# Each weight transfer of 1 MB reads two 512 KB blocks with 4 KB per partition, not one block with 8 KB

## The diff under test

The host lays out each half chunk (1 MB) as two blocks, each of 128 partitions with 4 KB: the first 4 KB of every partition lie together in memory, and then the second 4 KB of every partition. Before, the 8 KB of a partition lay together. The transfer stays one instruction of 1 MB with one semaphore; its pattern on the memory side now has two runs of 4 KB for each partition, 512 KB apart. The place of every element in SBUF is as before.

```diff
                 for i in range(2):
-                    sp.dma_start(ring[:, n % RING, UE * i:UE * i + UE], a["weights"][n, i]).then_inc(
-                        S("raw%d_%d" % (n % RING, i)), 16)
+                    sp.dma_start(ring[:, n % RING, UE * i:UE * i + UE].rearrange("p (b e) -> p b e", b=2),
+                                 a["weights"][n, i].rearrange("b p e -> p b e")).then_inc(S("raw%d_%d" % (n % RING, i)), 16)
...
             w = w.reshape(128, KD, 2, UNIT_COLS).transpose(0, 2, 1, 3)
-        return w.reshape(128, 2, UE).transpose(1, 0, 2)
+        return w.reshape(128, 2, 2, UE // 2).transpose(1, 2, 0, 3)
```

## What the kernel has to compute

```python
h = rms_norm(x, mix_norm_w)
proj = h @ w_in                                   # (256, 1024) @ (1024, 5640)
...
y = (jax.nn.sigmoid(ga + merge_b[0]) * (attn @ w_attn_branch)
     + jax.nn.sigmoid(gm + merge_b[1]) * (hm @ w_mlstm_branch))
x = x + y @ w_out
...
q = (hf @ w_query).reshape(T, PEER_HEADS, PEER_KEY_DIM)
...
u = w_down[ec]                                    # rows of the chosen experts
a = jax.nn.gelu(jnp.einsum('cd,chkd->chk', xc, u), approximate=False)
vv = w_up[ec]
return jnp.einsum('chk,chkd->cd', gc * a, vv)
```

## Where the time went without the edit

| | |
|---|---|
| time, median of 3 runs | 239.7 us (239.44 to 240.14) |
| profiled execution, its own time | 239.72 us |
| its span on the slowest core | 237.8 us (all cores: 235.6 to 237.8) |
| mean granted TensorE clock | 0.750 to 0.763 of full speed |
| busy: PE, DVE, ACT, POOL | 62%, 60%, 23%, 30% of the span |
| weight transfers | 38 of 1024.0 KB, median 20.0 us from issue to landing |
| expert transfers | 33 issues, median 25.0 us from issue to landing |

### One profiled run, no edit

How to read it: one execution, slowest core, us unless ns; L and a number is a source line. 1 busy time by engine, 2 the same in 40 slices (tenths; PEclk the granted TensorE clock), 3 DMA queues, 4 the chain that set the end, 5 groups by cost and what they waited for, 6 DMA issues and landing times.

```text
span 237.8 us, 4481 instructions; the slowest of 8 cores (235.6 to 237.8 us)
## 1 busy us (share of the span) xinstructions
PE 147.2 (62%) x1848; PEld 103.7 (44%) x1848; DVE 142.3 (60%) x343; ACT 55.9 (23%) x108; POOL 72.1 (30%) x62
## 2 busy tenths in 40 slices
PE   0579999599999986978756370055653333323323
PEld 0279999499789876836644050011110000000000
DVE  1735499999579645151269019888885556345543
ACT  2490615417820322170020030211110000000000
POOL 2069453453620000000226623035876416000000
PEclk9979999999999998699997766555555555555555
DMA  6999999999999999999999999999999999999950
GB/s 172 290 343 331 339 321 350 336 349 343 349 338 347 325 322 329 321 349 335 349 340 338 338 303 347 347 346 339 339 336 346 321 342 349 313 343 342 329 189 25
DMA packets 11387, 76.15 MB, mean 320 GB/s; under 512 B 1696, under 2 KB 1856, under 8 KB 2408
## 3 DMA queue, kind: packets, MB, share of 16 engines
q1 hardware_dynamic: 6616, 42.32, 53.0%
q0 software_dynamic: 4752, 33.56, 41.6%
HBM read 75.74 MB, written 0.13 MB: 319 GB/s over the span
## 4 chain that ended last, share of the span: by engine, by line
DMA 38%; PE 31%; DVE 15%; issue 9%; ACT 3%; POOL 1%; SPq 1%; DVEq 0%; ACTq 0%; POOLq 0%
DMA ring<-in_experts,vm 25%; PE kv L874 10%; DMA mkbuf<-in_keysT 9%; PE own L922 5%; PE kv L876 5%; DMA ring<-in_weights 4%; PE kv L922 4%; DVE ring L838 3%; DVE mkbuf L559 3%; DVE wlo L477 2%; PE kv L1105 1%; POOL ring L343 1%; ACT whi L388 1%; PE kv L1088 1%; ACT whi L367 1%
## 5 line engine op out<-in xcount | busy, mean ns | idle before, releaser
L1105 PE MATMUL kv<-ring,vm 128*32 128x256 f32 x256 | 34.6, 631 | 58.6 <-DVE vm L828 58.6
L838 DVE SCALAR_TENSOR_TENSOR ring<-ring,xT 128x1024 f32<-128x1024 f32 x32 | 39.1, 1223 | 22.1 <-DMA ring<-in_experts,vm 22.1
L343 POOL DMA_INDIRECT ring<-in_experts,vm x31 | 34.8, 1123 | 42.4 <-PE kv L1105 26.3
L1105 PEld LDWEIGHTS kv<-ring,vm 128*32 128x32 f32 x256 | 7.4, 140 | 85.2 <-issue 85.2
L293 POOL TENSOR_TENSOR wlo<-ring,whi 128x704 fp32r<-128x704 f32 x8 | 17.9, 2236 | 28.2 <-ACT whi L367 15.5
L922 PE MATMUL own<-ring,hbuf 128*32 128x128 f32 x512 | 19.9, 304 | 9.0 <-issue 8.8
L465 ACT ACTIVATE vm<-vm 128x1 f32<-128x1 f32 x32 | 6.5, 203 | 72.6 <-DVE ring L838 72.6
L922 PEld LDWEIGHTS own<-ring,hbuf 128*32 128x32 f32 x512 | 16.5, 122 | 10.5 <-issue 10.0
L477 DVE TENSOR_TENSOR wlo<-ring,whi 128x1344 fp32r<-128x1344 f32 x8 | 14.9, 1861 | 5.7 <-ACT whi L367 3.5
L329 POOL TENSOR_TENSOR xT<-hbuf,rb 128x256 f32<-128x256 f32 x4 | 2.8, 726 | 50.7 <-DVEq L734 50.7
L828 DVE TENSOR_SCALAR vm<-con,vm 128x32 f32<-128x32 f32 x32 | 12.5, 392 | 8.7 <-ACT vm L465 8.7
(11 more groups left out here) (225 smaller groups left out, 244.4 us busy)
## 6 DMA issues: line engine op xcount, KB each, us to landing
ring<-in_weights SPq DMA_DIRECT2D x38, 1024.0 KB, 20.0
xT<-in_xT SPq DMA_DIRECT2D x2, 512.0 KB, 5.0
mkbuf<-in_keysT SPq DMA_DIRECT2D x1, 1024.0 KB, 21.5
ring<-in_experts,vm POOLq DMA_INDIRECT x33, 25.0
out<-nat SPq DMA_DIRECT2D x1, 128.0 KB, 1.7
angles<-in_angles SPq DMA_DIRECT2D x2, 32.0 KB, 19.0
con<-in_con SPq DMA_DIRECT2D x1, 56.0 KB, 18.8
vec<-in_vec SPq DMA_DIRECT2D x1, 39.0 KB, 4.4
```

The costliest lines, as they stand in the source:

```text
L343: P.indirect_dma_start(gring[:, slot, :], None, a["experts"], bass.IndirectOffsetOnAxis(ap=expert[:, grp, k:k + 1], axis=0)).then_inc(S("r ...
L838: V.scalar_tensor_tensor(out=down, in0=down, scalar=1.0, in1=xrep, op0=ALU.mult, op1=ALU.mult, accum_out=dots[:, i:i + 1]).then_inc(S("dot ...
L1105: last = mm(acc[OWN * j:OWN * j + OWN, :], spread[:, i % 2, :], gring[:, slot, at:at + D // GH], start=False, stop=i == GATHERS - 1)
```

## On the chip

New time over old: 1.0106, so slower.

The kernel takes 242.67 us (median of 4 runs, 241.53 to 243.78) against 239.57 us before (239.31 to 240.14): a ratio of 1.0106 with a 95% interval of 1.0072 to 1.014, slower by some 2.5 us as the ratio has it and 3.1 us between the medians. The profiled execution took 242.44 us, with spans of 237.5 to 240.6 us on the cores.

What follows compares the result with a forecast made beforehand. The prediction took the kernel as bound by its DMA transfers, whose bytes stay; 239.7 us plus 0.3 us of packet cost that shows gave 240.0 us, range 238.6 to 243.6 us.

Steps and rivals of the forecast that it cites:

- the transfers set the end: Whole kernel: bound by its DMA transfers, 76.15 MB over 237.8 us set the end; the change removes no byte.
- the packets double and the bytes stay: The 38 weight transfers, 128 rows of 8 KB each: 4,864 packets become 9,728, with no byte removed.
- two packets of 4 KB take as long as one of 8 KB: Weight transfers: two 4 KB packets take the same 386 ns of their engine as one of 8 KB; weights' time stays.
- a tenth to a fifth of the packets' cost would show: Weight transfers: the shared memory side hides most of the packets' cost; 0.3 us or so is added to 239.7 us.
- The size of a packet's cost: Hardware queue: 21 us left over, spread over roughly 1,400 small packets and completions, are at most 15 ns each.
- the rival: Weight transfers: engines are the limit, each of 4,864 new packets costs 15 ns; 4.6 us more, 244.3 us; slower: chance 0.39.
- a later handover to the expert rows doesn't set the end: Last weights beside first expert rows: group 1's routing may move by some microseconds, but total bytes still set the end.
- The forecast's own mechanism: Weight transfers: packet costs mostly hidden behind the memory side shared by eight cores, so only 0.3 us or so shows.

## Review

### Why the prediction was right that transfers set the end, and wrong that a packet's cost is hidden

**The main cause.** The change reads the weights with twice as many packets for the same bytes, on DMA engines that are busy for 1.00 of the time while weights are loaded. Each packet costs its engine about 9 ns beside its bytes: the median is 309 ns for 8 KB, 159 ns for 4 KB, 84 ns for 2 KB. 4,864 more packets x 9 ns over 16 engines are 2.7 us, and the kernel became slower by 3.1 us between the medians (ratio 1.0106, interval 1.0072 to 1.014). With 4 KB packets that lie side by side in memory, and so without the distance of 512 KB, the kernel took 242.63 us against 240.04; with the distance but 8 KB packets 239.52 us; with 2 KB packets, 14,592 more than before, 249.41 us. The records tell how long a packet occupies its engine; whether the 9 ns arise in the engine or in what it waits for isn't separated.

**That the transfers set the end: right.** The DMA share is 1.00 while weights are loaded in both kernels, and the time lost there is still lost at the end: the landing of the bytes, as a mean over the eight cores, lags by 2.26 us when 38 of the 76 MB have landed and by 2.96 us at the end. Over the eight cores the engines' mean busy time in the two queues, worked out from the packets, rose from 225.3 to 227.9 us, by 2.6 us, and the mean span from 236.6 to 239.5 us, by 2.9 us.

**That the packets double and the bytes stay: right.** The hardware queue went from 6,616 to 11,480 packets with 42.32 MB in both.

**That two packets of 4 KB take as long as one of 8 KB, as the memory side hides what a packet costs: wrong.** This is the step that failed. The argument was that weights and scattered expert rows run at the same rate, so memory must set it, and a tenth to a fifth of the packets' cost would show, 0.3 us. Equal rates for equal packets can't tell the two limits apart: both queues had packets of 8 KB. What the records show is a sum. About 62% of the 8 KB packets take 311 ns or less, and the others are held up; the mean is 386.4 ns. With 4 KB packets it is 395.4 ns for the same bytes, with 2 KB packets 414.8 ns: plus 9.0 and 28.4 ns, where the medians rise by 9 and 27 ns. The time held up (mean less median, for 8 KB) was 77 and 74 ns in two kernels with 8 KB packets, 77 and 76 ns in two with 4 KB, and 79 ns with 2 KB, so nothing of the cost was swallowed that these runs could show. That 9.0 meets 9 so exactly is chance, as the two kernels with 8 KB packets differ by 3 ns. What holds the packets up wasn't tried.

The Trainium skill ("DMA: Bandwidth & Descriptors", section "Bandwidth", part "Where 436 GB/s comes from") puts the ceiling of the 16 engines' ports at about 435 GB/s, which divided by 16 is 27.2 GB/s, and the memory's share of a core at about 358 GB/s, the one that binds for transfers from memory. The trace agrees with the first: 4,096 bytes more take 309 - 159 = 150 ns, 27.3 GB/s. The rates lie below the second. A limit of the memory's bytes alone would have left the rate with weights at its 341 GB/s; it fell to 328 in the same stretch (30 to 60 us), so here the packets' own time counts below that figure.

**The size of a packet's cost: the estimate was too high, and was used only for the rival.** From the two queues' totals it was at most 15 ns, with 4.6 us for the change; the records give 9 ns and 2.7 us. That rival, the prediction's strongest way to a slower kernel, had the mechanism that the runs show. The 21 us that the estimate spread over some 1,400 packets belong on the slowest core to 1,624 packets shorter than 8 KB, and about half of them lie in 256 packets of 4 KB (mean 235 ns), which were held up longer than others; so they were not a cost per packet alone. The records of single packets, or the fastest transfers of each size, would have given 9 ns beforehand: the trace of the kernel before already holds packets of 4 KB (159 ns in the median) beside those of 8 KB.

**That a later handover to the expert rows doesn't set the end: right, with a small remainder.** On the slowest cores the first gather of expert rows was issued at 130.71 us, 125.49 before, and the last weight products ended some 5 us later. As a mean over the eight cores the first gather was issued at 129.6 us, 126.2 before, 3.4 us later, and the bytes at the end lag by 3.0 us. With the last four of the 19 weight chunks put back to 8 KB packets the kernel still took 242.62 us against 240.04, and so the handover isn't the cause. A remainder of 0.76 us is lost there, of which the packets' own cost is the smaller part. The engines' busy share from 120 to 150 us fell from 0.989 to 0.976, 0.4 us of idle time, but it was also 0.982 with 8 KB packets in two blocks, so for the change this is not clear of what runs scatter. With 2 KB packets it is clear: 0.937, or 1.6 us of idle time.

**The forecast as a whole.** It named 240.0 us with the likeliest outcome within 0.3%; 242.67 us lies in its range of 238.6 to 243.6 us, on the side that it held for a little less likely. The forecast's own mechanism gave 0.3 us, and 3.1 us were measured between the medians (2.5 us by the ratio); that the time still lies in the range is owed to the range's upper part, which made room for the rival's too high 4.6 us, and not to the forecast's working.

### What to carry to other kernels

Where the DMA engines are busy all the time, count packets as well as bytes: on this chip each one costs its engine about 9 ns, so the same bytes are about 2.3% dearer in rows of 4 KB than in rows of 8 KB (9 of 386 ns) and 7% in rows of 2 KB (28 of 386 ns). Whether the rows lay 256 bytes or 512 KB apart made no difference here (ratios of 1.0095 and 1.0106 to the kernel before, with intervals that overlap). A busy share of 1.00 doesn't show such a loss; compare GB/s stretch by stretch, and the time at which so many bytes have landed. Don't take the gain upward from this rule: rows of 16 KB in transfers of 2 MB were slower by 0.6%, and the cause of that stays open.

### What was not expected of the hardware

- The cost of a packet isn't hidden behind what holds packets up: 4 KB packets have a median of 159 ns where half of 309 would be 155, and the mean for the same bytes rose from 386.4 to 395.4 ns. The Trainium skill ("DMA: Bandwidth & Descriptors", section "Specifications") has transfers of 512 B and more at line rate; here rows of 4 KB cost the kernel 1.1% and rows of 2 KB 3.8%, all well above that size.
- A linear rule fits the medians of the records up to 8 KB: about 9 ns, and 1 ns more for each 27.3 bytes. The completion of 4 bytes takes 9 ns, a packet of 2 KB 84 ns, of 4 KB 159 ns, of 8 KB 309 ns.
- The sync queue's issue of the last four weight transfers took 12.09 us with 4 KB packets, 3.54 us with 8 KB ones, at the same number of instructions (10.6 to 14.1 and 3.2 to 4.3 us over the eight cores). It looks as if the queue took only so many packets ahead; that is argued, not shown, and with 8 KB packets for these four transfers alone the kernel still took 242.62 us.
- Reading from two blocks 512 KB apart in turn with 8 KB rows cost nothing (239.52 against 240.04 us, ratio 0.9979).
- Chips differ more than the change: the kernel before took 240.04 us on one and 243.58 us on another, so only ratios on one chip can be compared.
